# Own banks for the first modulation sums, VectorE modulating the second set, and VectorE norming the heads of every second chunk

## The chip, the cores and the metric
One Trainium2 chip, one program on all 8 of its cores, each on its own slab of tokens. The metric is device time in microseconds of the slowest core.

## The reference, cut to what matters
One layer of a hybrid backbone, d = 1024. `h = rmsnorm(x) * (1 + scale1) + shift1` with `shift, scale, gate = split(silu(c) @ w_ada + b_ada)` (6144 columns). `h @ w_in` gives q, k, v, g of a bidirectional retention (4 heads of 128, chunks of 128), `hu` of an order-2 Hyena (1536 channels: short convolution, then two long convolutions whose filters a small MLP makes, each filter divided by its sum of absolute values), and two branch gates. The retention output is normed per head: `(o - mean) * rsqrt(var + eps)`, times `silu(g)`. The branches are merged and projected, then comes a SwiGLU FFN with a second modulation, and a last RMSNorm.

## The kernel before, in words
Each core has 1536 tokens in three sets of 512: a and b (two halves of one slab) and c (context). Activations lie feature by token: a set is 8 tiles of 128 features x 512 tokens, and a projection of 128 output features is 8 matmuls into one PSUM bank.

Five programs (TensorE, ScalarE, VectorE, GpSimd, and SyncE, which issues DMAs) walk one hand-written list, `stage_order()`; each skips the stages it has no function for, and works off its own in list order. They meet at semaphores that count finished steps. PSUM has 8 banks. `Banks.take` gives the next bank of a ring (a tuple of banks, each with its own turn) and `free` makes TensorE wait until the bank's last tenant was emptied. Rings: LOW = 0 to 3, HIGH = 4 to 7, ALL, and `early(ch)` = 0 to 5 for the first chapters, as banks 6 and 7 collect the filters' norms.

The opening: `z` is the filter MLP; `eo(i, o)` makes a block of the filters (L455, two banks of LOW), which VectorE multiplies with a window (`eo`, L1176). `sq` and `rms` make the sum of squares of a set (ScalarE squares, GpSimd adds, TensorE sums, ScalarE takes the root, L932 and L935). `ada(i)` (L482) is a block of `silu(c) @ w_ada`: 512 columns for i < 4, 256 after, 16 matmuls of 2 columns for each 256; VectorE evicts it with the bias (L1218). Sums 0 and 1 are the scale of the first modulation, 2 and 3 the shift; `mod1` makes `(1 + scale) * g` of 0 and 1. `hx(t, k)` (VectorE, L1266) multiplies tile k by the root, and `h(t, k)` (ScalarE, L951) modulates it: `scale * x + shift`. Sums 0 and 1 stand after block 5 of the filters, 2 and 3 after block 9, and each of them takes banks of LOW.

Then 15 chapters (`for ch in range(15)`): `hu` of sets a and b for one chunk of 128 channels (L523, 8 matmuls each; ScalarE evicts a, VectorE b, L1276), `cv` the short convolution two chapters later (L546 to L548, evicted by ScalarE, L984), `trp` and `trm` its transposes (L555, L556), GpSimd's `halo` and `diag`. Beside them `side[ch]` is worked off: `mx` (for each of 10 lag pairs and both orders the larger of two absolute filter values: VectorE takes the absolute for o = 0, L1187, ScalarE for o = 1, L914, VectorE the maxima, L1191), `norm` (L463, sums them over lags in bank 6 or 7), `sums` (ScalarE copies the row, L894, TensorE turns it to a column, L470, VectorE inverts it and makes the bias rows, L1197 to L1213), further `ada`, `kd` (the filters' spectra), and the squares of set c. Chunks 4, 8 of hu need the second and third block of their weights (`whu`). GpSimd issues the weight loads on its queue in list order; the initial ones are four modulation blocks and two of the three `whu` blocks. Blocks of modulation weights from 12 on are loaded in the context stage (list `late`), after `prod`.

Much later, from 404 to 560 us, the retention output: `output_order(t)` gives for the four chunks of a set `att` (masked products), `o` (L758 to L764, the output of four heads in one HIGH bank), VectorE's `bn_stats` of it, `rstd` for two chunks at once (ScalarE; VectorE makes -mean * rstd, L1457), `on(t, c)` (ScalarE, L1092: `(o - mean) * rstd`, four activations of 128x128), `got` (L772, four transposes; VectorE multiplies by silu(g), L1462). It is spread between projections, gates (L783) and branch outputs (L799). L1385 is VectorE's scalar_tensor_tensor of the state scan, 128x128 out of PSUM.

Of the kernel before, what the change touches and what calls it, by code (L numbers as in the profile page):

```python
# [125 lines left out]
def stage_order():  # L126
    o = [("win", 0), ("win", 1), ("z", 1, 0), ("z", 1, 1), ("z", 2, 0), ("z", 1, 2), ("z", 2, 1), ("mask",)]
    for i in range(10):
# [10 lines left out]
        if i == 5:  # L139
            o += [("decay",), ("rms", "a"), ("ada", 0), ("ada", 1), ("mod1",)]  # L140
# [11 lines left out]
    terms = [(f, n) for f, n in LAGS]  # L152
# [37 lines left out]
    late = [("load", "ada", i) for i in (12, 13, 14)]  # L190
    for i in range(12, 20):
        late.append(("ada", i))
        if i + 3 < 20:
            late.append(("load", "ada", i + 3))
# [48 lines left out]
def lay_out(known):  # L243
# [183 lines left out]
    def mod_load(i):  # L427
        return L_wa[i] if i < 4 else L_wa[4 + i % 4] if i < 12 else L_wa[8 + (i - 12) % 3]


    def early(ch):
        return (0, 1, 2, 3, 4, 5) if ch < 4 else ALL

    def tensor_program(pe):
# [38 lines left out]
        def ada(i):  # L473
            c0, w = MODS[i]
            ps = B.take("ada", i, ring=LOW)
# [9 lines left out]
        def kd(o, f, b):  # L485
# [3 lines left out]
            for q in (1, 3, 0, 2):  # L489
                ps = B.take("kd", o, f, b, q, ring=ALL)  # L490
# [24 lines left out]
        def hu(t, ch):  # L515
            ps = B.take("hu", t, ch, ring=ALL if t == "c" else (6, 7) if t == "a" and ch < 2 else early(ch))
# [3 lines left out]
            for k in range(8):  # L520
                if ch == 0:
                    pe.wait_ge(A.sem, A["h", t, k])
                ins = pe.matmul(ps, lhsT=WHU[:, k, ch * 128:(ch + 1) * 128], rhs=HT[t][:, k, :], start=k == 0, stop=k == 7)  # L523
# [34 lines left out]
        def tr(name, ch, sign):  # L558
            ps = B.take(name, ch, ring=ALL)
# [293 lines left out]
    def scalar_program(act):  # L853
# [88 lines left out]
        def h(t, k):  # L942
            act.wait_ge(V.sem, V["hx", t, k])
            if k == 0 and t == "a":
                act.wait_ge(V.sem, V["ada", 3])
            elif k == 0 and t == "b":
                act.wait_ge(V.sem, V["eo", 9, 1, 1])
# [137 lines left out]
        def on(t, c):  # L1085
            if c % 2 == 0:
                act.wait_ge(V.sem, V["nmr", t, c // 2])
            if c >= 2:
                act.wait_ge(P.sem, P["got", t, c - 2])
            for h4 in range(4):  # L1090
                i = (c % 2) * 4 + h4
                ins = act.activation(out=ON[c % 2][:, h4, :], in_=B["o", t, c][:, h4 * 128:(h4 + 1) * 128], func=AF.Identity, bias=NMR[:, i:i + 1], scale=RST[:, i:i + 1])  # L1092
# [47 lines left out]
    def vector_program(v):  # L1140
# [38 lines left out]
        def mx(f, o, n):  # L1179
            m = LAGS.index((f, n))  # L1180
            if m == 0 and o == 0:
                v.wait_ge(A.sem, A["h", "b", 7])
# [49 lines left out]
        def kd(o, f, b):  # L1232
            bs, bp = BSB[f, o]
            a, ap = B["kd", o, f, b, 0], B["kd", o, f, b, 2]
            if f == "c" and o == 0:
                v.wait_ge(P.sem, P["rms", "b"])
            if (o, f, b) == (0, "s", 0):
                v.wait_ge(P.sem, P["ada", 11])
# [23 lines left out]
        def hx(t, k):  # L1262
# [3 lines left out]
            v.tensor_tensor(out=x, in0=x, in1=NRS[t], op=ALU.mult).then_inc(V.sem, 1); V("hx", t, k)  # L1266

# [172 lines left out]
        def o_(t, c):  # L1440
# [5 lines left out]
            if c % 2 == 0 and before:  # L1446
                v.wait_ge(A.sem, A["on", *before])
# [7 lines left out]
        def rstd(t, p):  # L1455
            v.wait_ge(A.sem, A["rstd", t, p])
            v.scalar_tensor_tensor(out=NMR, in0=MV[:, :, 0], scalar=-1.0, in1=RST, op0=ALU.mult, op1=ALU.mult).then_inc(V.sem, 1); V("nmr", t, p)  # L1457

# [74 lines left out]
        def yf(t, oc):  # L1533
            if oc == 0:
# [14 lines left out]
        stages = dict(z=z, mask=mask, decay=decay, eo=eo, mx=mx, sums=sums, ada=ada, mod1=lambda: scales("a1", A1, 8, n1g, 1), mod2=mod2, kd=kd, hx=hx, hu=hu, trm=trm,  # L1549
                      prod=prod, inv1=inv1, inv2=inv2, cprod=cprod, cinv1=cinv1, cinv2=cinv2, kdec=kdec, cdec=cdec, kv=kv, ckv=ckv,  # L1550
                      att=att, o=o_, rstd=rstd, got=got, y=y, wo=wo, h2=h2, fa=fa, f2=f2, yf=yf)
# [5 lines left out]
    def gpsimd_program(pool):  # L1557
# [68 lines left out]
        def load(what, i=None):  # L1626
            if what == "ada":
                if i == 4:
                    pool.wait_ge(P.sem, P["ada", 3])
                elif i in (12, 13):  # L1630
                    pool.wait_ge(V.sem, V["prod", 0, 3])
                elif i == 14:
# [378 lines left out]
```

## Time and profile before
| what | value |
|---|---|
| runs | 986.75, 989.01, 1069.49 us (median 989.01) |
| profiled execution | 985.5 us |
| span of its slowest core, 6 | 984.0 us (all cores 977.1 to 984.0) |
| busy | TensorE 893.9 us (91%), VectorE 457.5 (46%), ScalarE 379.2 (39%), GpSimd 148.4 (15%) |
| chain that ended last | TensorE 81%, VectorE 6%, DMA 5%, ScalarE 4% |

Times in rows are microseconds from the span's start, of core 6. In rows in order of time, neighbours that run without a pause are one row (xN); "[8.1 <-X]" is the idle time before and what ended it. A wait row is "who <- whom: total, times, longest". In DMA rows the last figure is the time from issue to landing.

### The profile page before, as it was taken

How to read it: one execution, taken by the hardware profiler on the slowest of the kernel's cores; microseconds unless marked ns; L12 is line 12 of the kernel's file. 1: busy time of each engine (PE TensorE's matmuls, PEld its weight loads, DVE VectorE, ACT ScalarE, POOL GpSimd, SP SyncE). 2: the span in 40 equal slices, each digit the busy share in tenths (PEclk: the TensorE clock that was granted, in tenths of full speed). 3: DMA queues.
4: the chain of work that ended last, by engine and by line, in shares of the span. 5: the costliest groups of instructions: out<-in, count | busy, mean ns of one | idle time of the engine just before them, and what ended most of it. 6: DMA issues, size and time to landing. Idle time of an engine off the chain costs nothing.

```text
span 984.0 us, 14461 instructions; the slowest of 8 cores (977.1 to 984.0 us)
## 1 busy us (share of the span) xinstructions
PE 893.9 (91%) x4722; PEld 414.4 (42%) x4722; DVE 457.5 (46%) x890; ACT 379.2 (39%) x636; POOL 148.4 (15%) x248
## 2 busy tenths in 40 slices
PE   3755979999998999888998989999999999999994
PEld 0211444444554545544543434444444444444442
DVE  4694443646556526745776644531222222322224
ACT  3536234456462436545357352431113111231111
POOL 4526327213334200100000201100000000000000
PEclk9999789999999999999999999999999999999998
DMA  9979921232467860591232499999110002100022
GB/s 176 199 99 159 173 75 66 69 136 28 60 86 108 119 97 22 108 151 43 87 129 65 84 188 159 211 157 164 34 54 11 22 33 75 33 11 33 34 85 96
DMA packets 76914, 91.98 MB, mean 93 GB/s; under 512 B 3016, under 2 KB 54920, under 8 KB 76586
## 3 DMA queue, kind: packets, MB, share of 16 engines
q0 software_dynamic: 50032, 45.88, 34.1%
q1 hardware_dynamic: 26810, 45.18, 14.7%
q8 instruction: 41, 0.67, 0.3%
q14 instruction: 31, 0.25, 0.1%
HBM read 121.19 MB, written 15.73 MB: 139 GB/s over the span
## 4 chain that ended last, share of the span: by engine, by line
PE 81%; DVE 6%; DMA 5%; ACT 4%; issue 3%; SPq 0%; POOL 0%; DVEq 0%; ACTq 0%; POOLq 0%
PE ps L829 23%; PE ps L840 12%; PE ps L523 8%; PE ps L783 7%; PE ps L670 5%; PE ps L810 4%; DMA arena<-xT 4%; PE ps L502 3%; PE ps L799 3%; PE ps L592 3%; PE ps L663 2%; PE ps L620 1%; PE ps L607 1%; ACT arena L1092 1%; DMA x1s<-arena 1%
## 5 line engine op out<-in xcount | busy, mean ns | idle before, releaser
L829 PE MATMUL ps<-arena 128*128 128x512 bf16 x1056 | 228.9, 379 | 0.0
L829 PEld LDWEIGHTS ps<-arena 128*128 128x128 bf16 x1056 | 103.4, 98 | 125.6 <-issue 1.7
L1521 DVE TENSOR_TENSOR arena<-ps,arena 128x512 bf16<-128x512 f32 x66 | 45.6, 691 | 163.7 <-PE ps L829 159.6
L840 PE MATMUL ps<-arena 128*128 128x512 bf16 x528 | 114.5, 379 | 0.0
L523 PE MATMUL ps<-arena 128*128 128x512 bf16 x288 | 79.4, 424 | 20.2 <-DVE sm L1218 14.3
L783 PE MATMUL ps<-arena 128*128 128x512 bf16 x384 | 91.4, 393 | 4.6 <-ACT arena L1104 4.6
L1124 ACT ACTIVATE arena<-ps 128x512 f32<-128x512 f32 x66 | 39.2, 595 | 143.9 <-PE ps L829 143.7
L1497 DVE SCALAR_TENSOR_TENSOR arena<-ps,sm,arena 128x512 f32<-128x512 f32 x48 | 35.9, 750 | 96.9 <-PE ps L840 82.9
L840 PEld LDWEIGHTS ps<-arena 128*128 128x128 bf16 x528 | 51.6, 98 | 62.3
L1113 ACT ACTIVATE arena<-arena 128x512 f32<-128x512 f32 x48 | 30.2, 630 | 118.2 <-DVE arena L1497 99.1
L670 PE MATMUL ps<-arena 128*128 128x512 bf16 x288 | 65.8, 379 | 0.0
L783 PEld LDWEIGHTS ps<-arena 128*128 128x128 bf16 x384 | 38.1, 101 | 51.8 <-issue 11.8
L523 PEld LDWEIGHTS ps<-arena 128*128 128x128 bf16 x288 | 29.5, 105 | 63.8 <-issue 39.6
L1470 DVE SCALAR_TENSOR_TENSOR arena<-arena,ps 128x512 f32<-128x512 f32 x48 | 32.2, 685 | 38.2 <-PE ps L799 30.1
L858 ACT ACT_TABLE_LOAD x32 | 41.1, 1283 | 22.3 <-DVE arena L1497 20.2
L799 PE MATMUL ps<-arena 128*128 128x512 bf16 x192 | 45.4, 379 | 0.0
L1104 ACT ACTIVATE arena<-ps 128x512 f32<-128x512 f32 x48 | 27.8, 594 | 39.2 <-PE ps L783 39.0
L810 PE MATMUL ps<-arena 128*128 128x512 bf16 x192 | 42.1, 379 | 0.2 <-DVE arena L1477 0.2
L670 PEld LDWEIGHTS ps<-arena 128*128 128x128 bf16 x288 | 27.4, 98 | 29.5
L1678 POOL DMA_DIRECT2D arena<-w_f x12 | 10.5, 908 | 187.2 <-DVE arena L1462 134.9
L455 PE MATMUL ps<-arena 128*128 128x512 bf16 x40 | 22.3, 593 | 17.5 <-DVE sm L1218 8.1
L984 ACT ACTIVATE arena<-ps,sm 128x512 bf16<-128x512 f32 x36 | 25.9, 746 | 25.8 <-PE ps L548 18.8
(223 smaller groups left out, 1203.8 us busy)
## 6 DMA issues: line engine op xcount, KB each, us to landing
arena<-w_in POOLq DMA_DIRECT2D x11, 1024.0 KB, 21.7
arena<-w_f POOLq DMA_DIRECT2D x10, 1024.0 KB, 31.9
arena<-w_ada POOLq DMA_DIRECT2D x16, 512.0 KB, 8.6
arena<-xT SPq DMA_DIRECT2D x3, 2048.0 KB, 22.0
arena<-xT SPq DMA_DIRECT2D x24, 256.0 KB, 5.0
x1s<-arena SPq DMA_DIRECT2D x24, 256.0 KB, 8.4
arena<-x1s SPq DMA_DIRECT2D x24, 256.0 KB, 2.7
yT<-arena SPq DMA_DIRECT2D x24, 256.0 KB, 2.1
```

The lines of the kernel that those rows point to most:

```text
L523: ins = pe.matmul(ps, lhsT=WHU[:, k, ch * 128:(ch + 1) * 128], rhs=HT[t][:, k, :], start=k == 0, stop=k == 7)
L670: ins = pe.matmul(ps, lhsT=w[:, k, h * 128:(h + 1) * 128], rhs=HT[t][:, k, :], start=k == 0, stop=k == 7)
L783: ins = pe.matmul(ps, lhsT=w[oc // 4][:, k, oc % 4 * 128:(oc % 4 + 1) * 128], rhs=HT[t][:, k, :], start=k == 0, stop=k == 7)
L799: ins = pe.matmul(ps, lhsT=w[:, k, oc * 128:(oc + 1) * 128], rhs=src[:, k, :], start=k == 0, stop=k == 3)
L810: ins = pe.matmul(ps, lhsT=WO[:, k, oc * 128:(oc + 1) * 128], rhs=MIXT[:, k, :], start=k == 0, stop=k == 7)
L829: ins = pe.matmul(ps, lhsT=w[cb][:, k, c:c + 128], rhs=HT[t][:, k, :], start=k == 0, stop=k == 7)
L840: ins = pe.matmul(ps, lhsT=WF2[k][:, oc * 128:(oc + 1) * 128], rhs=UT[:, k, :], start=k == 0, stop=k == 21)
L858: act.preload_act_table_set(name)
L1124: act.activation(out=SA[ch % 2], in_=B["fa", t, ch], func=AF.Silu).then_inc(A.sem, 1); A("fa", t, ch)
L1470: v.scalar_tensor_tensor(out=tg, in0=tg, scalar=1.0, in1=B["y", t, oc, i], op0=ALU.add, op1=ALU.mult).then_inc(V.sem, 1); V("m", t, oc, i)
L1497: v.scalar_tensor_tensor(out=out, in0=B[stage, t, oc], scalar=g, in1=old, op0=ALU.mult, op1=ALU.add).then_inc(V.sem, 1); V(what, t, oc)
L1521: v.tensor_tensor(out=UT[:, ch, :], in0=B["fb", t, ch], in1=SA[ch % 2], op=ALU.mult).then_inc(V.sem, 1); V("ut", t, ch)
```

## The change
1. The order of the opening. Sums 0 and 1 with `mod1` move from after filter block 5 to after block 9; behind them come all eight `hx` of set b, then sums 2 and 3, the loads of modulation blocks 4 and 5 and of the second `whu` block (taken from the initial loads), then `h` of a and b in turn, `hu a 0`, the loads 6, 7 and the third `whu` block, `diag`, `hu b 0`, `hu a 1`, `hu b 1`.
2. Sums 0 to 3 take banks 6 and 7 in turn, and `hu a 0` and `a 1` the ring 0 to 5.
3. `h` of set b is a VectorE tensor_scalar.
4. The side work is one group of two lag pairs a chapter: `mx` in chapters 0 to 4, `norm` one later in 1 to 5, the context's sums in chapter 1, the long filter's in 5. The buffers of the maxima are 8 in a ring, so a `mx` waits for the `norm` four before it. Sums 4 and 5 stand in chapter 2 (ahead of its norms), 6 and 7 in 4, 8 and 9 in 5; 10 and 11 go to the context stage.
5. `early` holds for chapters below 6, and for the transposes and the context's spectra.
6. `on` of odd chunks is four VectorE tensor_scalars.

```diff
         if i == 5:
-            o += [("decay",), ("rms", "a"), ("ada", 0), ("ada", 1), ("mod1",)]
+            o += [("decay",), ("rms", "a")]
...
-        if i == 9:
-            o += [("ada", 2), ("ada", 3)]
+    o += [("ada", 0), ("ada", 1), ("mod1",)] + [("hx", "b", k) for k in range(8)] + [("ada", 2), ("ada", 3), ("load", "ada", 4), ("load", "ada", 5), ("load", "whu", 1)]
     for k in range(8):
-        o += [("h", "a", k), ("hx", "b", k)]
-    o += [("hu", "a", 0)] + [("load", "ada", i) for i in range(4, 8)] + [("load", "whu", 2)] + [("diag", ch) for ch in range(2)]
-    o += [("h", "b", k) for k in range(8)]
+        o += [("h", "a", k), ("h", "b", k)]
+    o += [("hu", "a", 0), ("load", "ada", 6), ("load", "ada", 7), ("load", "whu", 2)] + [("diag", ch) for ch in range(2)]
...
-    side = {0: [("mx", f, o, n) for f, n in terms[:4] for o in range(2)],
-            1: [("mx", f, o, n) for f, n in terms[4:8] for o in range(2)] + [("ada", 4), ("load", "ada", 8), ("ada", 5), ("load", "ada", 9)],
-            2: [("norm", f, o, n) for f, n in terms[:2] for o in range(2)] + [("sums", "c", 0), ("sums", "c", 1)] + [("norm", f, o, n) for f, n in terms[2:6] for o in range(2)]
-            + [("mx", f, o, n) for f, n in terms[8:] for o in range(2)] + [("ada", 6), ("load", "ada", 10), ("ada", 7), ("load", "ada", 11)],
-            3: [("norm", f, o, n) for f, n in terms[6:] for o in range(2)] + [("sums", "s", 0), ("sums", "s", 1), ("ada", 8)],
-            4: [("ada", 9), ("kd", 0, "c", 0), ("kd", 1, "c", 0)] + [("sq", "c", k) for k in range(4)],
-            5: [("ada", 10), ("ada", 11)] + [("sq", "c", k) for k in range(4, 8)], 6: [("rms", "c")],
+    side = {0: mx(0), 1: norms(0) + mx(1) + [("sums", "c", 0), ("sums", "c", 1)], 2: [("ada", 4), ("load", "ada", 8), ("ada", 5), ("load", "ada", 9)] + norms(1) + mx(2),
+            3: norms(2) + mx(3), 4: [("ada", 6), ("ada", 7)] + norms(3) + mx(4) + [("kd", 0, "c", 0), ("kd", 1, "c", 0)] + [("sq", "c", k) for k in range(4)],
+            5: norms(4) + [("sums", "s", 0), ("sums", "s", 1), ("ada", 8), ("ada", 9)] + [("sq", "c", k) for k in range(4, 8)], 6: [("rms", "c")],
...
     def early(ch):
-        return (0, 1, 2, 3, 4, 5) if ch < 4 else ALL
+        return (0, 1, 2, 3, 4, 5) if ch < 6 else ALL
...
-            ps = B.take("ada", i, ring=LOW)
+            ps = B.take("ada", i, ring=(6, 7) if i < 4 else LOW)
...
-            pe.wait_ge(A.sem, A["on", t, c])
+            pe.wait_ge(*((V.sem, V["on", t, c]) if c % 2 else (A.sem, A["on", t, c])))
...
+        def h(t, k):
+            if t != "b":
+                return
+            if k == 0:
+                v.wait_ge(V.sem, V["ada", 3])
+            v.wait_ge(V.sem, V["hx", t, k])
+            v.tensor_scalar(out=HT[t][:, k, :], in0=XT[t][:, k, :], scalar1=A1[:, k, 1:2], scalar2=colm[:, k, 1:2], op0=ALU.mult, op1=ALU.add).then_inc(V.sem, 1); V("h", t, k)
...
+        def on(t, c):
+            if c % 2 == 0:
+                return
+            v.wait_ge(V.sem, V["nmr", t, c // 2])
+            if c >= 2:
+                v.wait_ge(P.sem, P["got", t, c - 2])
+            for h4 in range(4):
+                ins = v.tensor_scalar(out=ON[1][:, h4, :], in0=B["o", t, c][:, h4 * 128:(h4 + 1) * 128], scalar1=RST[:, 4 + h4:5 + h4], scalar2=NMR[:, 4 + h4:5 + h4], op0=ALU.mult, op1=ALU.add)
+            ins.then_inc(V.sem, 1); V("on", t, c)
+            B.emptied("dve", "o", t, c)
...
-        for i in range(2):
+        for i in range(1):
             pool.dma_start(out=WHU[:, :, i * 512:(i + 1) * 512], in_=weights(win_d, 2048 + 512 * i, 512)).then_inc(L_whu[i].sem, 16); L_whu[i]("all")
```

## Rows read from the trace of the kernel before
**Rows 1.** the page's busy time, share of the span and instructions of TensorE
```profile
PE 893.9 (91%) x4722; PEld 414.4 (42%) x4722; DVE 457.5 (46%) x890; ACT 379.2 (39%) x636; POOL 148.4 (15%) x248
```

**Rows 2.** busy time of each engine in two stretches; PEclk is TensorE's granted clock
```profile
core 6: us, PE busy (x) PEld busy (x) DVE busy (x) ACT busy (x) POOL busy (x), PEclk, DMA share, GB/s
100.00:142.00 42.00, 36.43 (x227) 17.38 (x226) 16.43 (x42) 11.88 (x20) 12.06 (x29) 0.79 0.58 98
...
142.00:211.00 69.00, 68.53 (x408) 32.10 (x407) 36.18 (x59) 35.52 (x59) 27.52 (x58) 1.00 0.22 77
```

**Rows 3.** waits of TensorE in the first 404 us: total, times, longest
```profile
PE ps L523 <- DVE sm L1218: 14.3, 2, 10.0
...
PE ps L455 <- DVE sm L1218: 8.1, 1, 8.1
```

**Rows 4.** VectorE in order of time: start, us, line, idle before and its releaser
```profile
54.24 0.23 DVE L1218 TENSOR_TENSOR sm<-ps,sm 128x8 f32<-128x8 f32 x2
...
55.03 2.48 DVE L1176 TENSOR_TENSOR arena<-ps,arena 128x512 bf16<-128x512 f32 x4
...
64.63 4.87 DVE L1176 TENSOR_TENSOR arena<-ps,arena 128x512 bf16<-128x512 f32 x8
...
70.02 5.00 DVE L1266 TENSOR_TENSOR arena<-arena 128x512 f32<-128x512 f32 x8
```

**Rows 5.** ScalarE in order of time, the same columns
```profile
70.18 5.75 ACT L951 ACTIVATE arena<-arena,sm 128x512 bf16<-128x512 f32 x8 [3.93 <-DVE sm L1218]
...
87.69 2.00 ACT L914 ACTIVATE arena<-arena 128x1024 bf16<-128x1024 bf16 x2
```

**Rows 6.** TensorE in order of time: sums, chunks of hu, norm and sums matmuls
```profile
67.96 1.85 PE L482 MATMUL ps<-arena 128*128 128x2 bf16 x64
...
78.20 10.78 PE L523 MATMUL ps<-arena 128*128 128x512 bf16 x24 [1.53 <-ACT arena L951]
...
99.74 5.86 PE L523 MATMUL ps<-arena 128*128 128x512 bf16 x16 [9.99 <-DVE sm L1218]
...
106.83 1.02 PE L463 MATMUL ps<-arena 128*1 128x512 bf16 x4
...
108.45 1.91 PE L470 MATMUL ps<-arena 1*128 1x1 f32 x16 [0.59 <-ACT arena L894]
...
113.88 5.62 PE L523 MATMUL ps<-arena 128*128 128x512 bf16 x16
...
130.88 5.65 PE L523 MATMUL ps<-arena 128*128 128x512 bf16 x16 [4.27 <-DVE sm L1218]
...
149.06 3.61 PE L523 MATMUL ps<-arena 128*128 128x512 bf16 x16
```

**Rows 7.** VectorE from 89 us: first maximum, the evictions behind them, first filter sum
```profile
89.69 0.41 DVE L1187 TENSOR_SCALAR arena<-arena 128x1024 uint16<-128x1024 uint16 x1
...
99.44 0.22 DVE L1218 TENSOR_TENSOR sm<-ps,sm 128x4 f32<-128x4 f32 x2
...
125.34 0.18 DVE L1197 RECIPROCAL sm<-ps 128x4 f32<-128x4 f32 x1 [2.85 <-PE ps L470]
```

**Rows 8.** GpSimd's queue: the loads at 71 us, and when the last landed
```profile
70.71 3.54 POOL L1565 DMA_DIRECT2D arena<-w_ada  x4 [17.21 <-PE ps L482]
...
arena<-w_in POOLq DMA_DIRECT2D x1, 1024.0 KB, 31.3
```

**Rows 9.** waits of TensorE from 400 to 600 us
```profile
PE ps L772 <- ACT arena L1092: 10.4, 7, 3.1
...
PE ps L758 <- ACT arena L1092: 1.6, 1, 1.6
```

**Rows 10.** TensorE: the transposes of set a's fourth chunk
```profile
427.63 0.38 PE L772 MATMUL ps<-arena 128*128 128x128 bf16 x4 [1.01 <-ACT arena L1092]
```

**Rows 11.** VectorE's groups by shape: busy us, mean ns, idle before
```profile
L1385 DVE SCALAR_TENSOR_TENSOR arena<-arena,sm,ps 128x128 f32<-128x128 f32 x80 | 21.8, 342 | 14.9 <-PE ps L715 14.9
```

More of the change, by code:

```diff
@@ new lines, in norms @@
+    def norms(j):
+        return [("norm", f, o, n) for f, n in LAGS[2 * j:2 * j + 2] for o in range(2)]
+    side = {0: mx(0), 1: norms(0) + mx(1) + [("sums", "c", 0), ("sums", "c", 1)], 2: [("ada", 4), ("load", "ada", 8), ("ada", 5), ("load", "ada", 9)] + norms(1) + mx(2),
+            3: norms(2) + mx(3), 4: [("ada", 6), ("ada", 7)] + norms(3) + mx(4) + [("kd", 0, "c", 0), ("kd", 1, "c", 0)] + [("sq", "c", k) for k in range(4)],
+            5: norms(4) + [("sums", "s", 0), ("sums", "s", 1), ("ada", 8), ("ada", 9)] + [("sq", "c", k) for k in range(4, 8)], 6: [("rms", "c")],
@@ L189, in stage_order @@
             conv.append(("prod", 1, j // 2))
-    late = [("load", "ada", i) for i in (12, 13, 14)]
-    for i in range(12, 20):
+    late = [("load", "ada", i) for i in (10, 11, 12)]
+    for i in range(10, 20):
         late.append(("ada", i))
@@ L489, in kd @@
             for q in (1, 3, 0, 2):
-                ps = B.take("kd", o, f, b, q, ring=ALL)
+                ps = B.take("kd", o, f, b, q, ring=ALL if f == "s" else early(0))
                 pe.wait_ge(*B.free("kd", o, f, b, q))
@@ L515, in hu @@
         def hu(t, ch):
-            ps = B.take("hu", t, ch, ring=ALL if t == "c" else (6, 7) if t == "a" and ch < 2 else early(ch))
+            ps = B.take("hu", t, ch, ring=ALL if t == "c" else early(ch))
             pe.wait_ge(*B.free("hu", t, ch))
@@ L558, in tr @@
         def tr(name, ch, sign):
-            ps = B.take(name, ch, ring=ALL)
+            ps = B.take(name, ch, ring=early(ch + 3))
             pe.wait_ge(*B.free(name, ch))
@@ L1090, in on @@
             for h4 in range(4):
-                i = (c % 2) * 4 + h4
-                ins = act.activation(out=ON[c % 2][:, h4, :], in_=B["o", t, c][:, h4 * 128:(h4 + 1) * 128], func=AF.Identity, bias=NMR[:, i:i + 1], scale=RST[:, i:i + 1])
+                ins = act.activation(out=ON[0][:, h4, :], in_=B["o", t, c][:, h4 * 128:(h4 + 1) * 128], func=AF.Identity, bias=NMR[:, h4:h4 + 1], scale=RST[:, h4:h4 + 1])
             ins.then_inc(A.sem, 1); A("on", t, c)
@@ L1190, in mx @@
                 v.wait_ge(A.sem, A["abs", m])
+            if m >= 4:
+                v.wait_ge(P.sem, P[("norm", LAGS[m - 4][0], o, LAGS[m - 4][1])])
             v.tensor_tensor(out=MX[f, o, n], in0=ab[:, 0:512], in1=ab[:, 512:1024], op=ALU.max).then_inc(V.sem, 1); V("mx", f, o, n)
@@ L1236, in kd @@
                 v.wait_ge(P.sem, P["rms", "b"])
+            if f == "c" and o == 0:
+                v.wait_ge(V.sem, V["mx", "s", 1, 7])
             if (o, f, b) == (0, "s", 0):
-                v.wait_ge(P.sem, P["ada", 11])
+                v.wait_ge(P.sem, P["ada", 9])
             if f == "s":
@@ L1446, in o_ @@
             if c % 2 == 0 and before:
-                v.wait_ge(A.sem, A["on", *before])
+                v.wait_ge(A.sem, A["on", before[0], before[1] - 1])
+                v.wait_ge(V.sem, V["on", *before])
             for h4 in range(4):
@@ L1548, in vector_program @@
         v.wait_ge(V.sem, V["pwo"])
-        stages = dict(z=z, mask=mask, decay=decay, eo=eo, mx=mx, sums=sums, ada=ada, mod1=lambda: scales("a1", A1, 8, n1g, 1), mod2=mod2, kd=kd, hx=hx, hu=hu, trm=trm,
+        stages = dict(z=z, mask=mask, decay=decay, eo=eo, mx=mx, h=h, sums=sums, ada=ada, mod1=lambda: scales("a1", A1, 8, n1g, 1), mod2=mod2, kd=kd, hx=hx, hu=hu, trm=trm,
                       prod=prod, inv1=inv1, inv2=inv2, cprod=cprod, cinv1=cinv1, cinv2=cinv2, kdec=kdec, cdec=cdec, kv=kv, ckv=ckv,
-                      att=att, o=o_, rstd=rstd, got=got, y=y, wo=wo, h2=h2, fa=fa, f2=f2, yf=yf)
+                      att=att, o=o_, rstd=rstd, on=on, got=got, y=y, wo=wo, h2=h2, fa=fa, f2=f2, yf=yf)
         for stage, *args in ORDER:
```

28 lines of the change are left out of this document (15 added, 13 removed).

## The prediction
> **What bounds the kernel now.** First the busy shares of the page [rows 1]: TensorE works 893.9 of 984.0 us, so only what removes its waits, or the time in which it runs at the lower clock, can shorten the run. Then the busy time by stretch [rows 2]: from 142 us on it is busy throughout (68.53 of 69.00) at a granted clock of 1.00, but from 100 to 142 the clock is 0.79. Third, what TensorE waited for in the first 404 us [rows 3]: two waits of a chunk of the Hyena projection (hu, L523) for VectorE's eviction of modulation sums (L1218), 14.3 us together, one of them 10.0; and 8.1 us of the filter blocks (L455) for the same eviction. Last the three engines in order of time [rows 4 to 7] for what is late next.
>
> The 8.1 us cost nothing today. VectorE empties the first two modulation banks at 54.24 and then works without a gap: two scales, blocks and heads from 55.03, blocks until 69.50 (64.63 + 4.87), the evictions of the third and fourth sum until 70.0 [rows 4]. At 70.18 ScalarE modulates set a, 0.72 us a piece [rows 5]. TensorE had waited for VectorE, which was the bound anyway. The 10.0 us are real: TensorE ends hu b 1 at 88.98 (78.20 + 10.78) and does the next chunk at 99.74 [rows 6], because VectorE takes eight pairs of maxima, 1.22 us each, from 89.69 to 99.44 before it empties the banks of the fifth and sixth modulation sums [rows 7]. The same again at 130.88, 4.3 us (14.3 - 10.0), behind the filter sums of VectorE, two sets from 125.34 on, at most 2.7 us each [rows 3, 6, 7].
>
> **The opening, up to hu b 1.** Removed ahead of 55.03 are two evictions and two scales, 0.79 us (54.24 to 55.03). So VectorE ends the filter blocks at 68.7. TensorE's first two sums now come behind the blocks: 64 matmuls in 1.85 us [rows 6], 67.2 to 69.0 when moved by the same 0.8. VectorE empties them at 69.1 and does the scales, 0.6 more: 69.7. ScalarE's root of set b waits for the first sum, done by 68.1; two operations of 0.7 [rows 5] end it at 69.5, beside that. Then comes what was not ahead of set a's modulation before: eight products of set b, 5.00 us [rows 4], to 74.7, and the third and fourth eviction, 75.0. **ScalarE begins set a 4.9 us later than now** and ends at 80.8; its last matmul at 81.3. Set b is modulated by VectorE beside it. I price this tensor_scalar by the product of the same shape, 0.62 us a piece: 5.0 us; the ends are 0.3 (nothing but half of it) and 0.8. At any of these it ends with or before ScalarE's 5.75 us, so it saves what ScalarE now does in series. TensorE then has 24 matmuls of hu in a row: 16 after a pause took 5.86 us, 16 at the upper clock 3.61 [rows 6], so 5.9 + 1.8 = 7.7, end 89.0. The late start and the parallel modulation cancel: no gain here, between 1.5 us lost and 2 gained.
>
> **From hu b 1 to hu a 2.** VectorE copies hu b 1 to 89.7 and does four pairs instead of eight: the second pair ends at 92.1. ScalarE's share of a pair, an absolute value of 1.0 us [rows 5], waits in the fourth for the maximum of the second: 93.1. The copy of the first sums row (0.6) ends at 93.7, the 16 small matmuls of both orders take 1.9 [rows 6], and hu a 2 starts at 95.6 instead of 99.74: **4.1 us gained**. Behind them VectorE has its two sets of filter sums, to 100; it is next needed when hu b 2 ends at 101.5, so they lie beside TensorE.
>
> **From hu a 2 to hu a 6.** Now 99.74 to 149.06, 49.3 us. Removed: the second bank wait, 4.3; four norm matmuls that now lie ahead, 1.0; one of two groups of sums matmuls, 1.9, with its wait for ScalarE, 0.6 [rows 6]. The fifth and sixth modulation sum come in and the eleventh and twelfth go out, equal work. The clock: chunks 2, 3 and 4 take 5.86, 5.62 and 5.65 for what takes 3.61 in chunk 6, 6.3 us too much, at a granted clock of 0.79 over the stretch [rows 2, 6]. Chunk 2 will still start after a pause of some 5 us, so 2.2 stay, and I leave one more half-likely restart before chunk 3 and one before chunk 6: 4.0 in all, 2.3 gained (ends: 6.3 gained, 3 lost). Added: the fifth and sixth sum take the banks in which the two short convolutions just ended and wait for ScalarE to empty them, 0.5; hu a 5 takes the bank of a context spectrum, which VectorE empties behind maxima, 0.3; and the sums rows of the long filter are now copied by ScalarE behind four squares of set c and their GpSimd partners. I take 2.0 there, with the present 0.6 and 4 as the ends. Sum: 4.3 + 1.0 + 1.9 + 0.6 + 2.3 - 2.8 = 7.3. After hu b 6 a convolution waits 0.6 for a modulation bank behind VectorE's filter sums (0 to 2). With the 4.1 before: **10.8 us**, and I round to 11, since chunks 3 and 4 lie between 0 and 2 too short for the pauses that made them slow. From there TensorE is saturated [rows 2] and nothing of this order changes; a start 11 us earlier goes through.
>
> **Modulation sums 10 and 11 move to the context stage**: same matmuls, same evictions, loads issued after the same product. 0, with 1 us either way.
>
> **DMAs.** The second block of hu weights (1 MB) goes from the start to behind the loads of the fifth and sixth modulation block. On GpSimd's queue the third block, issued behind the four at 74.2, landed 31.3 us later, at 105.5, with 3 MB ahead of and in it, from 70.7 on [rows 8]: 11.6 us a MB. The second block is then the second MB: 72 + 23 = 95; it is needed by hu a 4, at 110 at the earliest (95.6, two chunks of 5.9 and 3.6, and small work, which takes 8.3 between chunks 2 and 3 today). The third lands at 118, needed after 150; blocks eight and nine of the modulation by 127, needed at about 134. Hidden, with 7 us to spare at the least.
>
> **Normed heads of odd chunks.** 24 of ScalarE's 48 pieces go to VectorE, whose nearest row of 128x128 out of PSUM (L1385) is 342 ns, 1.1 us for four [rows 11], ends 0.9 and 1.6. TensorE waits 10.4 us in seven waits for the transposes, and 1.6 once for a bank [rows 9], but most are for the even chunk, whose start and length on ScalarE stay. What goes is the step between two transposes of a pair: 427.63 comes 1.0 us of waiting behind its partner [rows 10]; twice (sets a and b, second pair) that is 1.0 plus the 0.2 of a broken stream, 2.4; in set c 1.4 of the bank wait; and 0.2 of gates that come earlier. **4.0 us** (ends 1 and 6). VectorE's extra 1.1 us a chunk delays its next mask product, which TensorE needs 1 us later or more.
>
> **Sum.** 11 + 4 = 15 us. The profiled execution took 985.5 (span 984.0 and 1.5 around it), so 970.5. The runs shown have 986.75 as lowest and 989.01 as median, 1.3 to 3.5 more; I forecast **971**. A measurement of this kernel tells about 2% from no change, 19.8 us; the forecast lies within.
>
> **Rivals.**
> *Clock restarts in each chapter.* Each of chunks 2 to 6 then costs 2.1 above 3.61, 10.5 instead of 4.0: 6.5 less gained, 977. For it: today three of five are slow [rows 6]. Against: chunk 6 is fast, with the same small work ahead of it and no wait. Chance 0.15. The Trainium skill, TensorE: Matmul & The Clock Gate, section "HAM oscillation — how this bites in real kernels", speaks for this rival: short bursts with a wait between each put the clock back every time. By that rule it would be the forecast if each chapter kept a wait; the trace agrees where the wait was 4.3 or 10.0 us.
> *Few pauses.* Clock up from chunk 3, the sums copy waits as now: 2.0 + 1.4 more, and 5 us from the heads: 966, or 963 if the opening gains its 2. Chance 0.22.
> *Heads give nothing*: VectorE reaches the odd heads as late as ScalarE did: 975. Chance 0.08.
> *Hidden elsewhere*: a load of the moved queue or a VectorE backlog holds TensorE back and takes most of the 11: 982. Chance 0.05.
> *Slower*: TensorE does not get back its upper clock between hu a 2 and chapter 6. Some 33 us of its work there at 3.61 a chunk then takes twice that; 33 less the 4.0 counted is 29, so 1000. It begins to lose once more than 15 us are at the lower clock. Against: chunk 2 itself regained it within its 5.86 us [rows 6]. Chance 0.03.
> *Forecast* as worked out, 967 to 975: 0.47.
>
> **How the numbers follow.** Below 968.5 (over 2% faster) lie the rival of few pauses, 0.22, and a part of 0.11 of the forecast: 0.33. Slower by over 2% needs over 1008, the upper part of the slower rival, 0.02; the rest, 0.65, is within 2%. The range 961 to 981 leaves out the two last rivals and the edges.
>
> **What would show it.** Right: no wait of L523 for L1218 over 1 us; set a's first modulation at about 75 with set b's on VectorE beside it; hu a 2 at 95 to 96 and chunk 6 near 137; the eight-microsecond wait of L455 gone without the blocks ending more than 1 us earlier; second transposes of a pair right behind the first. Wrong: chunk 2 no earlier than 98; a new wait of several us for the sums copy; L523 waiting for w_in; chunks 3 to 6 at over 5 us each.

## The result, and the profile after

The kernel after took 980.5 us (median; 978.54 to 982.61), a ratio to before of **0.9933, interval 0.9905 to 0.9961**, some 6.6 us less. The ratio leaves out two of the five runs of the kernel before, which the chip ran in a slower state, and sets 980.5 against 987.11 instead of the 989.01 of all. The forecast was 971, a gain of 15 to 18 us, in a range from 961 to 981; the time lies at its far edge. The profiled execution took 982.61 with a span of 981.1 (slowest core 5; core 6, on which the rows of before were taken, 970.0).

The page's busy times, to set beside [rows 1]:

```profile
PE 891.3 (91%) x4722; PEld 415.6 (42%) x4722; DVE 472.9 (48%) x922; ACT 366.0 (37%) x604; POOL 149.5 (15%) x248
```

VectorE has 15.4 us more of work and ScalarE 13.2 less: the modulation of set b and half the heads moved. TensorE, after, in order of time (start, duration, line, idle before and its releaser), core 6:

```profile
65.86 1.85 PE L479 MATMUL ps<-arena 128*128 128x2 bf16 x64 [0.31 <-DVE sm L1217]
73.18 10.75 PE L520 MATMUL ps<-arena 128*128 128x512 bf16 x31 [5.47 <-ACT arena L948]
...
89.03 3.54 PE L467 MATMUL ps<-arena 1*128 1x1 f32 x16 [0.94 <-ACT arena L891]
92.90 5.16 PE L520 MATMUL ps<-arena 128*128 128x512 bf16 x15 [0.33 <-issue]
...
108.55 3.63 PE L520 MATMUL ps<-arena 128*128 128x512 bf16 x15
...
120.27 5.30 PE L520 MATMUL ps<-arena 128*128 128x512 bf16 x16 [1.04 <-DVE arena L1251]
...
135.27 1.89 PE L520 MATMUL ps<-arena 128*128 128x512 bf16 x8 [1.30 <-DVE sm L1196]
139.87 4.38 PE L499 MATMUL ps<-arena 128*128 128x512 bf16 x12 [2.71 <-DVE sm L1217]
```

The two waits of [rows 3] on hu, 10.0 and 4.3, are gone, and chunk 2 starts at 92.90 where it started at 99.74 [rows 6]. Chunk 4 runs at the upper clock (3.63), chunk 5 (5.30) not wholly. The last two rows show new waits: hu b 6 for VectorE's filter sums, 1.30, and the first products of the long filter (kd, L499) for the eviction of a modulation sum, 2.71. Behind the latter the clock is down again, as the windows of 120 to 122, 132 to 134 and 142 to 144.5 us on this core show (the number behind POOL's is the granted clock; 0.5 is the 1.2 GHz level):

```profile
120.20:122.00 1.80, 1.73 (x5) 0.68 (x6) 1.80 (x3) 1.05 (x2) 0.00 (x0) 0.54 0.00 0
...
132.00:134.00 2.00, 1.90 (x16) 0.77 (x14) 1.84 (x2) 0.63 (x1) 1.86 (x2) 1.00 0.00 0
...
142.00:144.50 2.50, 2.50 (x8) 0.61 (x6) 0.00 (x0) 0.58 (x1) 1.76 (x4) 0.55 0.94 387
```

From the timeline of all eight cores I took when each stage begins on TensorE, and its mean over the cores. "Inverse" is the first matmul of the second inverse (L620 before, L617 after).

```
                    hu a 0   to hu a 2  to hu a 6  to hu a 7  to hu a 11  to inverse  to the end
before               70.5      28.0       48.5       14.7       50.6        91.4        677.0
after                74.6      20.4       39.5       19.4       50.6        95.9        673.2
```

Up to hu a 6 the kernel after is 12.6 us ahead (147.0 against 134.4), as forecast or better. In chapter 6 it gives back 4.7, between hu a 11 and the inverse 4.5. The stretch from there to the end, with the heads, gains 3.8. So 12.6 - 9.2 + 3.8 = 7.2. The question is what took the 9.2. TensorE's waits on core 6 between 130 and 300 us, after (total, times, longest), then the windows of after and, last, the third of them before:

```profile
PE ps L499 <- DVE sm L1217: 2.7, 1, 2.7
PE ps L604 <- ACT arena L1034: 1.9, 1, 1.9
PE ps L617 <- DVE arena L1298: 1.8, 1, 1.8
PE ps L531 <- DVE arena L1324: 1.6, 1, 1.6
PE ps L520 <- ACT arena L1010: 1.4, 1, 1.4
PE ps L520 <- DVE sm L1196: 1.3, 1, 1.3
PE ps L604 <- DVE sm L1217: 1.2, 1, 1.2
```

```profile
100.00:142.00 42.00, 35.68 (x270) 17.92 (x271) 25.76 (x51) 21.70 (x35) 26.99 (x49) 0.95 0.43 80
142.00:211.00 69.00, 68.64 (x359) 31.15 (x364) 35.37 (x56) 33.03 (x53) 15.28 (x43) 0.98 0.34 114
211.00:258.00 47.00, 42.16 (x240) 20.50 (x242) 25.50 (x44) 24.46 (x53) 14.60 (x38) 1.00 0.39 46
...
211.00:258.00 47.00, 47.00 (x252) 22.38 (x249) 29.63 (x49) 24.64 (x50) 13.18 (x35) 1.00 0.44 96
```

From 100 to 142 the clock is 0.95 instead of 0.79 [rows 2], but from 211 to 258, where the kernel before had TensorE busy for all of the 47 us, it now works 42.16. The new waits there, none over 2 us, are each for a PSUM bank. The first tile of inverse 1 (L604) waits 1.9 for the bank of the context's first convolution, which ScalarE empties (L981) behind decay tables and a copy; the profile names the table that ScalarE makes next (L1034). The same line waits 1.2 for modulation sum 10 (L1217), and a short convolution (L531) waits for inverse 1's eviction (L1324). The 1.8 of L617 is neither new nor a bank: inverse 2 waits for VectorE's product, and did so before (L620, 1.8).

A bank is dealt in turn from a ring, here that of all eight (`Banks.take`). The edit, with the chunks 4 and 5, the first transposes and the context spectra moved to a ring of six, takes 22 tiles out of that ring ahead of chapter 6 (hu 4 and 5 of both sets, four convolutions, three pairs of transposes, eight context spectra), and 22 modulo 8 is 6: **the later tiles of the ring take other banks than before.** The third and fourth convolution of set c leave the ring too, as `early` counts their chapters, and behind them the banks are the old ones again. Tiles of one ring always follow each other at eight takes, so such a shift changes a tile's predecessor only where a tile of another ring (a modulation sum, a filter norm, an early convolution) shares the bank. Worked out from the two lists, and with the sums that the edit moves, 31 of the ring's 139 tiles from hu a 6 on stand behind another predecessor. The first tile of inverse 1 is one of them: after, it takes bank 2 directly behind the context's first convolution and waits for ScalarE; before, it took bank 0 and started at 238.02, ahead of ScalarE's eviction. After, then before, core 6:

```profile
227.83 0.69 ACT L981 ACTIVATE arena<-ps,sm 128x512 bf16<-128x512 f32 x1
229.02 3.61 PE L604 MATMUL ps<-arena 128*128 128x512 bf16 x16 [1.85 <-ACT arena L1034]
...
238.02 3.61 PE L607 MATMUL ps<-arena 128*128 128x512 bf16 x16
238.84 0.69 ACT L984 ACTIVATE arena<-ps,sm 128x512 bf16<-128x512 f32 x1
```

The theory was that the shift made the new waits; its rival was that TensorE, being earlier, simply meets slower feeders.

### The profile page after: what moved, and what is told of

It reads as the page before. It is cut to its first block, busy times and chain, and to the rows that moved or that the text cites. A ratio compares the mean times of both kernels' runs of the same rounds, so it can differ in the third digit from the quotient of the medians.

```text
span 981.1 us, 14485 instructions; the slowest of 8 cores (970.0 to 981.1 us)
## 1 busy us (share of the span) xinstructions
PE 891.3 (91%) x4722; PEld 415.6 (42%) x4722; DVE 472.9 (48%) x922; ACT 366.0 (37%) x604; POOL 149.5 (15%) x248
## 4 chain that ended last, share of the span: by engine, by line
PE 79%; DVE 6%; DMA 6%; issue 3%; ACT 3%; SPq 1%; POOL 1%; DVEq 0%; ACTq 0%; POOLq 0%
PE ps L826 23%; PE ps L837 12%; PE ps L780 7%; PE ps L520 6%; PE ps L667 6%; PE ps L807 4%; DMA arena<-xT 4%; PE ps L499 3%; PE ps L796 3%; PE ps L589 2%; PE ps L660 2%; PE ps L604 1%; PE ps L617 1%; DMA x1s<-arena 1%; DMA arena<-w_ada 1%
## 5 line engine op out<-in xcount | busy, mean ns | idle before, releaser
L826 PE MATMUL ps<-arena 128*128 128x512 bf16 x1056 | 228.9, 379 | 0.0
L837 PE MATMUL ps<-arena 128*128 128x512 bf16 x528 | 114.4, 379 | 0.0
L780 PE MATMUL ps<-arena 128*128 128x512 bf16 x384 | 90.7, 391 | 5.1 <-ACT arena L1101 5.1
L520 PE MATMUL ps<-arena 128*128 128x512 bf16 x288 | 72.7, 402 | 9.4 <-DVE arena L1275 4.5
L667 PE MATMUL ps<-arena 128*128 128x512 bf16 x288 | 67.3, 386 | 0.0
L796 PE MATMUL ps<-arena 128*128 128x512 bf16 x192 | 45.4, 379 | 0.0
L807 PE MATMUL ps<-arena 128*128 128x512 bf16 x192 | 42.1, 379 | 0.2 <-DVE arena L1498 0.2
L452 PE MATMUL ps<-arena 128*128 128x512 bf16 x40 | 21.0, 566 | 20.2 <-DVE arena L1173 16.1
L981 ACT ACTIVATE arena<-ps,sm 128x512 bf16<-128x512 f32 x36 | 26.0, 749 | 27.6 <-PE ps L545 19.6
```

The costliest lines, as they stand in the source:

```text
L667: ins = pe.matmul(ps, lhsT=w[:, k, h * 128:(h + 1) * 128], rhs=HT[t][:, k, :], start=k == 0, stop=k == 7)
L780: ins = pe.matmul(ps, lhsT=w[oc // 4][:, k, oc % 4 * 128:(oc % 4 + 1) * 128], rhs=HT[t][:, k, :], start=k == 0, stop=k == 7)
L796: ins = pe.matmul(ps, lhsT=w[:, k, oc * 128:(oc + 1) * 128], rhs=src[:, k, :], start=k == 0, stop=k == 3)
L807: ins = pe.matmul(ps, lhsT=WO[:, k, oc * 128:(oc + 1) * 128], rhs=MIXT[:, k, :], start=k == 0, stop=k == 7)
L826: ins = pe.matmul(ps, lhsT=w[cb][:, k, c:c + 128], rhs=HT[t][:, k, :], start=k == 0, stop=k == 7)
L837: ins = pe.matmul(ps, lhsT=WF2[k][:, oc * 128:(oc + 1) * 128], rhs=UT[:, k, :], start=k == 0, stop=k == 21)
```

## The experiments

All ratios are to the kernel before on the same chip; the chips differ by some us, so times are compared through them.

**The ring's turn alone, on the kernel after.**

```
-        self.of, self.latest, self.before, self.done, self.turn = {}, {}, {}, {}, {}
+        self.of, self.latest, self.before, self.done, self.turn = {}, {}, {}, {}, {tuple(range(8)): 6}
```

> The kernel after, with the turn of the ring of eight banks starting at 6, so that from chapter 6 on each tile takes the bank that it took in the kernel before (22 takes fewer come from that ring ahead of it). Theory (the short new waits of the convolution and context stages, on L604 for L1034 and L1217, L531 for L1324, L589 and L520 for L1217, some 5 us in all, come from the shifted banks): 3 to 5 us shorter up to the context inverses than after, 977, ratio to before 0.989. Rival (they come from the two modulation sums that were put between, or from TensorE being earlier than its feeders): within 1 us of after, the waits on other lines but as long in sum.

Measured 976.12 us, ratio **0.9838** (0.9818 to 0.9858), about 9 us faster than after's 0.9933 and the fastest of all. That is more than expected. The banks are those of the kernel before only up to the context's third convolution, but 33 of the 139 tiles have another predecessor than in after. Its stages are below. Core 6's waits from 130 us to the inverse:

```profile
PE ps L467 <- ACT arena L891: 1.5, 1, 1.5
PE ps L479 <- ACT arena L981: 1.4, 2, 0.8
PE ps L589 <- ACT arena L1030: 1.1, 1, 1.1
PE ps L499 <- DVE sm L1217: 0.8, 1, 0.8
PE ps L520 <- ACT arena L1010: 0.7, 1, 0.7
```

L604, L531 and L617 wait for nothing now; the first tile of inverse 1 stands behind a convolution of set b and starts at 227.78 on core 6 without a wait. On the mean over the cores TensorE's waits from hu a 11 to the inverse, that of the inverse itself included, sum to 3.2 us, against 10.3 after and 7.0 before. Of the 4.5 us given back there by after, 3.3 are thus such waits and 1.1 the two further modulation sums (0.54 for the 16 matmuls of each).

```
                    hu a 0   to hu a 2  to hu a 6  to hu a 7  to hu a 11  to inverse  to the end
after, turn 6        74.5      20.3       39.6       17.2       50.6        88.1        674.5
before, turn 2       70.5      27.7       43.5       14.7       50.6        91.5        675.5
after, turn 3        74.1      20.4       47.1       17.2       50.6        91.5        671.8
set b by ScalarE     74.5      24.1       38.4       19.7       50.6        97.3        671.9
squares later        74.5      20.3       39.6       24.8       52.4        87.7        670.4
```

The 674.5 of turn 6 is not to be set beside the others: on its chip cores 4 to 7 needed 8 to 9 us more from the inverse to the end than cores 0 to 3, in all four kernels profiled there. Cores 0 to 3 alone took 670.0.

**The same shift given to the kernel before** (the turn starts at 2).

> The kernel before, with nothing changed but the turn of its ring of eight banks, which starts at 2: from the second half on each tile takes the bank that it takes in the kernel after (shifted by 2 there, as 22 takes fewer leave it). Theory (the gain of the opening was given back through this alignment): the kernel before gets slower by what was given back, from hu a 6 to the context inverses 156.7 us becomes 163 to 166; 996 to 999, ratio 1.007 to 1.010. Rival (the alignment only hurts with the two modulation sums between, or only when VectorE is late at chapter 6): under 3 us, ratio at most 1.003.

Measured 980.31, ratio **0.9936** (0.9920 to 0.9952): faster, where theory had slower and rival no change. Both fell. The stretch from hu a 6 to the inverse is as before to 0.1 us. What changed is ahead of it, 5.0 us between hu a 2 and hu a 6, and core 6 shows which wait (70 to 142 us):

```profile
PE ps L523 <- DVE sm L1218: 10.2, 2, 10.0
```

[rows 3] had 14.3: the second one, 4.3, is gone. In the kernel before hu a 4 took bank 2 directly behind modulation sum 8, which VectorE empties behind the filter sums; with turn 2 it takes bank 4, behind a short convolution. So the alignment isn't good or bad as such. It decides which tile comes right behind one whose engine is behind at that point, and in another order of work the same alignment falls otherwise. It also bounds what the shift explains: given to the kernel before, it does not lengthen the context stage (91.5, with waits of 7.4). The waits of after come from the shift together with the rest of the edit, of which the two modulation sums moved there are a part; which part counts for how much isn't shown. The number alone, without any edit of the order, is worth what the whole change was measured to be worth.

**A third alignment** (turn 3, on after).

> The kernel after with the ring's turn starting at 3, a third alignment that neither kernel has. Theory (any alignment with few reuses of a bank within two takes does; after has 8 of them in this stretch, turn 6 has 5, this one 7, and 13 within four takes against 21 and 16): between the two, 0.986 to 0.991. Rival A (the alignment of the kernel before was the good one by tuning, any other is as slow as after): 0.993. Rival B (the alignment of after is a bad accident): 0.984 to 0.986.

980.15, ratio 0.9933 (0.9911 to 0.9956). This is the number of rival A, but not by its cause. The context stage is 4.4 us shorter than after's (91.5), with waits of 6.8 us in sum, but hu a 6 now takes bank 3 behind modulation sum 9 and waits, core 6:

```profile
PE ps L520 <- DVE sm L1217: 7.7, 1, 7.7
```

My count of short reuses said nothing of this: of 7, one stood behind the engine that was late.

**The modulation sums 8 and 9 ahead of the filter sums** of chapter 5, on after.

```
-5: norms(4) + [("sums", "s", 0), ("sums", "s", 1), ("ada", 8), ("ada", 9)] + ...
+5: [("ada", 8), ("ada", 9)] + norms(4) + [("sums", "s", 0), ("sums", "s", 1)] + ...
```

> The kernel after, with the modulation sums 8 and 9 of chapter 5 ahead of the last norms and the filter sums of the long filter. Theory (VectorE empties the banks of sums 8 and 9 behind its own sums of the long filter, and the first long filter product of TensorE waits 2.9 us for that): the wait of L499 for L1217 goes, hu a 6 comes later by nothing, 2 to 3 us gained: 978 against 980.5. Rival (VectorE is the bound there: what waited for L1217 then waits for its sums or for the spectra L1251 and later): 0, the wait stands on another line.

985.38 (its before 991.14), ratio 0.9931 (0.9913 to 0.9949): no faster than after, the rival held. The wait of 2.7 us is gone from L499; hu a 6 comes 0.9 later, and hu b 6 waits for VectorE's sums instead, 2.1 us on the mean.

**Sums 10 and 11 back in chapter 5**, beside that and turn 6.

```
-late = [("load", "ada", i) for i in (10, 11, 12)]; for i in range(10, 20): ...
+late = [("load", "ada", i) for i in (12, 13, 14)]; for i in range(12, 20): ...
+5: [("ada", 8), ("ada", 9)] + norms(4) + [sums s] + [("ada", 10), ("ada", 11)] + ...
```

> The kernel after with the ring's turn starting at 6 (as in the run that took that alone), modulation sums 10 and 11 back out of the context stage to the end of chapter 5, and sums 8 and 9 ahead of the last norms. Theory A (moving two sums costs and gives nothing by itself; chapter 5 has no room free): 1 us of TensorE's work a pair moves from the context stage to chapter 5, total within 2 us of the run with the turn alone, ratio to before 0.982 to 0.986. Theory B (the sums in the context stage disturb the banks there): 3 us faster than that, 0.981 or lower. Theory C (the loads of sums 10 and 11, issued in chapter 4, come too late or VectorE is the bound in chapter 5): a wait of some us at chapter 5, 0.987 or more.

980.2, ratio 0.9939 (0.9926 to 0.9953): theory C, 10 us worse than turn 6 alone. From hu a 11 to the inverse it takes 91.8 instead of 88.1, though two sums fewer lie there. hu a 2 to hu a 6 takes 46.8 instead of 39.6, since sum 10 waits for a bank that VectorE empties behind its sums:

```profile
PE ps L479 <- DVE sm L1196: 5.7, 1, 5.7
```

Leaving these two out of chapter 5 is thus no neutral move in this alignment, as I had it.

**The squares of set c one chapter later**, on turn 6.

```
-... ("kd", 1, "c", 0)] + [("sq", "c", k) for k in range(4)],
-5: ... + [("sq", "c", k) for k in range(4, 8)], 6: [("rms", "c")],
+5: ... + [("sq", "c", k) for k in range(4)], 6: [("sq", "c", k) for k in range(4, 8)] + [("rms", "c")],
```

> The kernel after with the ring's turn starting at 6 and the squares of set c (GpSimd and ScalarE) one chapter later, in 5 and 6 instead of 4 and 5. Theory (VectorE's small sums of the long filter take 1.3 to 1.7 us instead of 0.4 to 0.7 beside GpSimd's adds of the squares, and TensorE's start into chapter 6 waits for that): VectorE's three steps L1208, L1210 and L1212 take 0.7, 0.4 and 0.7 again, hu 6 to hu 7 gets 1 to 2 us shorter than the 17.2 of the turn alone; ratio to before 0.982. Rival (what is left there is the clock after the small matmuls of norms and sums): 17.2 stays, 0.984; or the squares then collide with later work, 0.985 or more.

975.63 (its before 985.19), ratio 0.9893 (0.9874 to 0.9913), 5 us worse than turn 6. VectorE's steps for the second filter row became as fast as expected, one of the first did not (last section), and a new wait for the squares ate more than that:

```profile
PE ps L510 <- POOL arena L1597: 6.9, 1, 6.9
```

**Only the heads, and all but the heads.** One is the kernel before with the `on` functions of the change, the other the kernel after with those undone.

> The kernel before with only the normed heads of odd chunks moved to VectorE. Theory (the heads pay what their stage shows, the opening the rest): the stretch from the first context inverse to the end gets 3.8 us shorter, as it did between before and after (677.0 to 673.2 on the mean over cores); 983 to 985 against 987 to 989, ratio 0.996. Rival (the stage got shorter because TensorE came to it earlier, or with another phase, and the heads give nothing): under 1 us shorter, ratio 1.000. In both the time up to the first context inverse stays at 303.7 us.

> The kernel after with the normed heads undone. Theory (the opening gains 11 us up to the chunk hu a 6 and gives some 8 back before the context inverses; heads 3.8): up to the context inverses 300.4 us on the mean as after, from there 677 as before; 984 to 985, ratio to before 0.997. Rival (the opening is worth all that was measured): as fast as after, 980.5, ratio 0.993.

Heads alone: 0.9954 (0.9934 to 0.9975), 4.6 us. All but the heads: 0.9975 (0.9960 to 0.9990), 2.5 us. Together 7.1, about the whole of the measured gain. The heads' waits on core 6 with them alone, then after; [rows 9] had 10.4 in seven:

```profile
PE ps L772 <- ACT arena L1092: 7.6, 5, 2.7
```

```profile
PE ps L769 <- ACT arena L1089: 7.0, 4, 2.7
```

The stretch up to the inverse stayed at 303.1 and 300.3, as expected. The stretch behind it can't be compared over chips, for the reason given with the table; so the 3.8 expected of it isn't confirmed by stage, only by the total. In the profile after, the transposes of a second pair run in one row, as the forecast had it, and VectorE's four steps of a chunk take 1.36 us (1.1 forecast):

```profile
421.00 1.01 PE L769 MATMUL ps<-arena 128*128 128x128 bf16 x8 [2.60 <-ACT arena L1089]
```

**Own banks for sums 0 to 3 alone**, on before.

```
-            ps = B.take("ada", i, ring=LOW)
+            ps = B.take("ada", i, ring=(6, 7) if i < 4 else LOW)
```

> The kernel before with own banks (6, 7) for the modulation sums 0 to 3 and nothing else: the wait of 8.1 us of the filter blocks for the evictions of sums 0 and 1 has no bank to wait for. Theory (VectorE sets the end of the opening, TensorE's wait is slack): the wait moves to another line (filter blocks for VectorE's own eviction of the blocks), hu a 0 starts within 0.5 us of before; ratio 1.000. Rival (the wait is on the path): hu a 0 some 2 to 8 us earlier, ratio 0.992 to 0.998.

Ratio 0.9995 (0.9985 to 1.0004). Theory held. The wait moved to VectorE's eviction of the blocks (3.6 us in the kernel before), and ScalarE starts set a at 70.27 instead of 70.18 [rows 5]:

```profile
PE ps L455 <- DVE arena L1176: 11.3, 3, 8.0
...
70.27 5.75 ACT L951 ACTIVATE arena<-arena,sm 128x512 bf16<-128x512 f32 x8 [3.65 <-DVE sm L1218]
```

**Set b modulated by ScalarE again**, on after (sixteen modulations in a row on ScalarE, hu of set b waits for those).

> The kernel after with set b modulated by ScalarE behind set a, as in the kernel before, all else as after (own banks, sums 0 to 3 behind the filter blocks). Theory (what VectorE's modulation saves is the series of the two sets, and only that pays for the 4 us later start): ScalarE ends set b 5.7 us behind set a, near 83, TensorE's hu b 1 ends 3 to 4 us later than after (84.6 on core 2), and the rest moves with it: ratio to before 0.996 to 0.998. Rival (TensorE is slowed by its clock there anyway, or VectorE's first maxima now start earlier and give it back): within 1 us of after, 0.993.

Ratio 0.9975 (0.9963 to 0.9988), 4 us worse than after: theory held. hu a 0 to hu a 2 takes 24.1 instead of 20.4.

```profile
75.29 11.38 ACT L945 ACTIVATE arena<-arena,sm 128x512 bf16<-128x512 f32 x16 [5.25 <-DVE sm L1214]
```

**The opening of after with the chapters of before**, first with the second hu load moved, then with it at the start.

```
+    o += [("ada", 0), ("ada", 1), ("mod1",)] + [("hx", "b", k) for k in range(8)] + [("ada", 2), ("ada", 3), ...]
+    for k in range(8):
+        o += [("h", "a", k), ("h", "b", k)]
...
     side = {0: [("mx", f, o, n) for f, n in terms[:4] for o in range(2)],
```

> The kernel before with the opening alone: own banks for the modulation sums 0 to 3, these behind the filter blocks, set b modulated by VectorE, the second hu load moved, the chunks from 2 on with their side work as before (bank waits of sums 4 to 7 behind eight pairs of maxima too). Theory (as the prediction had it: late start and parallel modulation cancel; the 11 us are the side work of the chapters): hu a 0 starts 4 us later (74.6 against 70.5), hu a 2 at 97 to 99 as before (98.5), the rest as before; ratio 0.998 to 1.000. Rival (the opening itself carries the gain): hu a 2 at 95, ratio 0.993 to 0.996.

> The kernel of the run with the new opening alone (chapters as before), with the second hu weight load left at the start of the program as in the kernel before. There cores 0, 2, 4, 6 waited 7.6 us for the modulation loads (L480 for w_ada) and came to hu 7 at 163 to 166, the cores without that wait at 155 to 157. Theory (the moved load alone made them wait; the opening with its other bank neighbours gains some 5 us by itself): no wait of L480 for w_ada, hu 7 at 155 to 157 on all cores, ratio to before 0.993 to 0.995. Rival (those cores get their loads late for another reason, or the load at the start delays set b's data): the wait stays on them or hu a 0 starts later, 0.998 to 1.002.

The first: 0.9995 (0.9984 to 1.0006). The number is the theory's, the way to it is not. hu a 2 itself starts at 86 to 91, since with the other ring it no longer stands behind sums 4 and 5. Most of that gain is lost again: the context's filter sums wait 4.2 for ScalarE's copy, chunk 4 waits 4.7 for VectorE's eviction of sum 8, and on cores 0, 2, 4 and 6 a modulation load is late, here core 0:

```profile
113.79 0.57 PE L480 MATMUL ps<-arena 128*128 128x2 bf16 x16 [6.68 <-DMA arena<-w_ada]
```

The second: no core waits for that load and hu a 7 starts at 154 to 158 on all, as expected; the ratio is 0.9982 (0.9970 to 0.9994), not the 0.993 to 0.995 that these starts had promised. In the profile the inverse begins 5.1 us before that of the kernel before, on another chip; where the rest of it goes I haven't settled, as the kernel before has no profile on this chip.

## Why the prediction missed, step by step

- **Opening, no gain (1.5 lost to 2 gained)**: right, hu b 1 ends 1.3 us earlier on the mean (87.6 to 86.3). hu a 0 starts 4.1 later (forecast 4.9), VectorE's modulation took 4.64 us for eight (5.0) and ended ahead of ScalarE's. That it pays for the late start is shown by the run without it. The 8.1 us of the filter blocks were worth nothing: shown by the own banks alone.
- **From hu b 1 to hu a 2, 4.1 gained**: over-sized, 2.3 on the mean; with the 1.3 of the opening hu a 2 comes 3.6 earlier. The sums matmuls took 3.54 instead of 1.91, at the lower clock.
- **hu a 2 to hu a 6, 7.3**: 9.0. Chunks 3 and 4 took about 3.6 us each. Chunk 5 waited 1.04 for the bank of a context spectrum instead of 0.3, and TensorE waited 0.7 for the long filter's sums copy on core 6 instead of 2.0. The forecast did not see that the 4.3 of it was a coincidence of banks: one number in the kernel before gains it too.
- **"After hu b 6 a convolution waits 0.6 for a modulation bank behind VectorE's filter sums (0 to 2)"**: the right wait, mis-sized: 2.4 on the mean (2.7 on core 6), at L499. VectorE ended its sums at 139.4, as GpSimd's adds ran beside them. Beside that hu b 6 waited for the filter sums on cores 5 and 6 (1.3), and the clock fell once more in this chapter, on core 6 behind the 2.71 (0.55 from 142 to 144.5), on core 2 in chunk 6 itself (5.12 us): 4.7 us given back here instead of 0.6.
- **"From there TensorE is saturated and nothing of this order changes"**: the step that failed. The order of the work hardly changed, but which tile frees whose bank did: 4.5 us back up to the inverse, and 7.8 less with another turn of the ring. That the turn takes these waits away is shown; how much of the 4.5 the shift made by itself stays open. [rows 2] had shown a TensorE busy throughout and I read it as a TensorE that nothing near could stop.
- **Sums 10 and 11 in the context stage, 0 ± 1**: their matmuls add 2 x 0.54 us there, within the bound as far as they alone go. A tile of inverse 1 now waits 1.2 behind sum 10 in its bank, which wasn't thought of.
- **DMA hidden**: no load wait of importance in the kernel after (1.5 us on core 5); with 6 and 7 used two chapters earlier it was up to 7.6 (core 0, 0.89 and 6.68).
- **Heads 4.0**: 3.8 in the profile, 4.6 (2.5 to 6.5) by themselves. Four of VectorE's steps took 1.36 us, four times the 342 ns of [rows 11]; the forecast's 1.1 went by that row's busy time (21.8 for 80).

Up to hu a 6 the forecast had 11.4, measured is 12.6; past it the forecast had 0.6 lost and 4.0 gained, measured is 9.2 lost and 3.8 gained. All that is missing is missing between hu a 6 and the inverse.

Of the rivals the one nearest in time was "hidden elsewhere" at 982, with 0.05; it named a load or a backlog of VectorE. The backlog was there, for 2.4 us. The larger part, the bank neighbours, stood in no rival. The Trainium skill's page "TensorE: Matmul & The Clock Gate", section "HAM oscillation — how this bites in real kernels", speaks of short bursts with a wait between each that put the clock back; the trace agrees for chunk 2 (5.16 us for what takes 3.63), behind small matmuls with waits of 1.95 and 0.94 us among them. Ahead of chunk 5 all eight cores have one wait of 1.04 us, and the chunk took 5.30 on four of them and 3.61 on the other four. That rival as a whole, a restart in every chapter, did not come: chunk 4 took 3.63, and on core 6 chunk 6 was at the upper clock too.

The fastest version is the change with the ring's turn at 6: 0.9838 to before, where after has 0.9933. Of the eight turns only 0, 3 and 6 were tried on it.

## What to carry to other kernels

Where tiles take PSUM banks from a ring in program order, leaving out or moving a take shifts the bank of every later one. Where tiles of other rings share these banks, some of the later tiles then stand behind another predecessor. List tile and predecessor before and after an edit, and look for each tile whose predecessor is emptied by an engine that is behind at that point. A turn of the ring costs one number. Try it on its own, on the kernel before too, since it may be worth as much as the edit. A TensorE that is busy for a whole stretch says that its waits are hidden in this alignment, not that it has slack for another.

## What I had not expected of the hardware

Several of VectorE's steps on one partition become two to three times as long while GpSimd adds. VectorE, then GpSimd, of the kernel after, core 6:

```profile
131.28 0.67 DVE L1208 TENSOR_TENSOR arena<-arena 1x512 f32<-1x512 f32 x1
132.05 1.31 DVE L1210 CAST arena<-arena 1x512 bf16<-1x512 f32 x1
133.46 1.57 DVE L1212 TENSOR_TENSOR arena<-arena 1x512 bf16<-1x512 f32 x1
...
136.40 1.73 DVE L1208 TENSOR_TENSOR arena<-arena 1x512 f32<-1x512 f32 x1
138.23 0.41 DVE L1210 CAST arena<-arena 1x512 bf16<-1x512 f32 x1
138.75 0.68 DVE L1212 TENSOR_TENSOR arena<-arena 1x512 bf16<-1x512 f32 x1
```

```profile
131.55 6.04 POOL L1597 TENSOR_TENSOR arena<-arena 128x512 f32<-128x512 f32 x4
```

GpSimd's four adds end at 137.6; of the steps shown, what VectorE starts after that takes 0.41 and 0.68, what it starts during them 1.31 to 1.73. Not every step is held up: the 128x4 of L1196 and L1201 between them took 0.16 each. With the squares a chapter later, on core 6, GpSimd's adds end at 136.26 and the second set is short:

```profile
133.57 1.56 DVE L1212 TENSOR_TENSOR arena<-arena 1x512 bf16<-1x512 f32 x1
...
136.50 0.68 DVE L1208 TENSOR_TENSOR arena<-arena 1x512 f32<-1x512 f32 x1
137.28 0.42 DVE L1210 CAST arena<-arena 1x512 bf16<-1x512 f32 x1
```

```profile
133.26 3.00 POOL L1597 TENSOR_TENSOR arena<-arena 128x512 f32<-128x512 f32 x2 [0.93 <-ACT arena L923]
```

The Trainium skill, "SBUF — State Buffer", section "SBUF: two separate sides", says that GpSimd and VectorE, for some of its instructions, share a pair of ports by an exclusive lock, held for a whole instruction. The durations agree: what is added is up to the length of one add (6.04 / 4 = 1.5 us), and nothing once the adds are over.
